# A hybrid decoder block: mixing weight tiles cast in DRAM first, loaded and stored by SyncE

## The edit

The 15 later tiles are cast from float32 to bf16 by DMAs from DRAM to DRAM (`wmb`), one in every fourth attention step from step 3 to 59. In the second half SyncE loads the bf16 tiles, and it does all 20 stores to `wsd`. The sums of the 15 tiles come one step later after the tile's start (6, 7, 9, 10 in place of 5, 6, 8, 9). The semaphores `ws0` to `ws2` count the new loads (5 x 16 = 80 each), and `small` takes the place of `hTd`.

```diff
+                                ('wmb', [20, 128, 2048], BF16), ...
@@ waits of TensorE on shared semaphores
-            E.wait_ge(self.sem('hTd'), 32)
+            E.wait_ge(self.sem('small'), 112)
-                E.wait_ge(self.sem('ws%d' % q), 32)
+                E.wait_ge(self.sem('ws%d' % q), 32 + (80 if q < 3 else 0))
@@ pool, value projection
-                if self.early_sum(g, 0):
-                    self.pool_wstore(E, self.early_sum(g, 0)[0])
@@ pool, attention
                 at = gp - self.sum_start(j)
-                if at == 0:
-                    self.pool_wload(E, j)
-                elif at in (5, 6, 8, 9):
-                    self.pool_wsum(E, j, (5, 6, 8, 9).index(at))
-                elif at == 10:
-                    self.pool_wstore(E, j)
+                if gp == 4 * (j - EARLY) + 3:
+                    self.pool_wcast(E, j)
+                if at in (6, 7, 9, 10):
+                    self.pool_wsum(E, j, (6, 7, 9, 10).index(at))
@@
+    def pool_wcast(self, E, j):
+        E.dma_start(out=self.io['wmb'][j], in_=self.io['wmix'][TILES[j]].rearrange('p q k n -> p (q k n)')
+                    ).then_inc(self.sem('wmc'), 16)
@@ sp, value projection, per chunk c
+            for j in range(3):
+                if EARLY_SUM[j] in range(self.v_group(c, 0), self.v_group(c + 1, 0) if c < 8 else 0):
+                    self.sp_wstore(E, j)
         self.sp_brow(E, 1)
+        self.sp_wstore(E, 3)
         self.sp_vt(E, 0)
+        self.sp_wstore(E, 4)
@@ sp, attention, at the end of the iteration of head hi
+            for gp in range(16 * hi, 16 * hi + 16):
+                for j in range(EARLY, 20):
+                    if gp == self.sum_start(j) + 10:
+                        self.sp_wstore(E, j)
+                    if gp == self.sum_start(j):
+                        self.sp_wload(E, j)
@@
+    def sp_wload(self, E, j):
+        if j == EARLY:
+            for q in (5, 6, 7):
+                self.wait_free(E, ('ada', q))
+        E.wait_ge(self.sem('wmc'), 16 * (20 - EARLY))
+        E.wait_ge(self.sem('wsto%d' % (j % 3)), 16 * (j // 3))
+        E.dma_start(out=self.wsum_of(j)[:, 0:4].rearrange('p q k n -> p (q k n)'), in_=self.io['wmb'][j]
+                    ).then_inc(self.sem('ws%d' % (j % 3)), 16)
+
+    def sp_wstore(self, E, j):
+        E.wait_ge(self.sem('wsum'), 4 * j + 4)
+        E.dma_start(out=self.io['wsd'][TILES[j]], in_=self.wsum_of(j)).then_inc(self.sem('wsto%d' % (j % 3)), 16)
```

More of the change, by code:

```diff
@@ L75, in dram @@
                                 ('vd', [N_HEADS, 128, 32, 128], BF16), ('od', [4, 128, S], BF16),
-                                ('w1b', [8, 128, 4096], BF16), ('w2b', [16, 128, 2, 1024], BF16)):
+                                ('wmb', [20, 128, 2048], BF16), ('w1b', [8, 128, 4096], BF16), ('w2b', [16, 128, 2, 1024], BF16)):
             io[name] = nc.dram_tensor(name, list(shape), dt, kind='Internal').ap()
@@ L497, in pe_product @@
             if q < 6:
-                E.wait_ge(self.sem('ws%d' % q), 32)
+                E.wait_ge(self.sem('ws%d' % q), 32 + (80 if q < 3 else 0))
             if NQ <= q < NQ + 3:
-                E.wait_ge(self.sem('ws%d' % ((tiles[0] - 12) // 2)), 64)
+                E.wait_ge(self.sem('ws%d' % ((tiles[0] - 12) // 2)), 64 + (80 if tiles[0] < 18 else 0))
             if q >= NQ and q % 4 == (NQ + 3) % 4:
-                E.wait_ge(self.sem('ws%d' % ((tiles[0] - 12) // 2)), 64 + 32 * ((t + 1) // 2))
+                E.wait_ge(self.sem('ws%d' % ((tiles[0] - 12) // 2)), 64 + 32 * ((t + 1) // 2) + (80 if tiles[0] < 18 else 0))
         if bank == 'B':
@@ L1830, in pool_wload @@
             E.wait_ge(self.sem('modc'), 2)
-        if j == EARLY:
-            for q in (5, 6, 7):
-                self.wait_free(E, ('ada', q))
         if j >= 3:
@@ L1836, in pool_wload, with wl_done @@
         E.dma_start(out=self.wsum_of(j)[:, 0:4], in_=self.io['wmix'][TILES[j]]).then_inc(self.sem('wl%d' % (j % 3)), 16)
-    def pool_wstore(self, E, j):
-        E.wait_ge(self.sem('wsum'), 4 * j + 4)
-        E.dma_start(out=self.io['wsd'][TILES[j]], in_=self.wsum_of(j)).then_inc(self.sem('wsto%d' % (j % 3)), 16)
+    def pool_wcast(self, E, j):
+        E.dma_start(out=self.io['wmb'][j], in_=self.io['wmix'][TILES[j]].rearrange('p q k n -> p (q k n)')
+                    ).then_inc(self.sem('wmc'), 16)
+    def wl_done(self, E, j):
+        if j < EARLY:
+            E.wait_ge(self.sem('wl%d' % (j % 3)), 16 * (j // 3 + 1))
+        else:
+            E.wait_ge(self.sem('ws%d' % (j % 3)), 16 * ((j - EARLY) // 3 + 1))
     def pool_wsum(self, E, j, i):
@@ L1847, in pool_wsum @@
         if i == 0:
-            E.wait_ge(self.sem('wl%d' % (j % 3)), 16 * (j // 3 + 1))
+            self.wl_done(E, j)
             E.tensor_tensor(out=s1, in0=a21, in1=a22, op=ALU.add).then_inc(done, 1)
@@ L2051, in sp @@
                     self.wait_free(E, ('xT', 0, kp))
-                E.dma_start(out=io['hTd'], in_=self.h_chunk(0)).then_inc(sem('hTd'), 16)
+                E.dma_start(out=io['hTd'], in_=self.h_chunk(0)).then_inc(sem('small'), 16)
             if c:
@@ L2087, in sp @@
         E.wait_ge(sem('hb'), 256)
-        E.wait_ge(sem('hTd'), 16)
-        E.dma_start(out=self.hc, in_=io['hTd']).then_inc(sem('hTd'), 16)
+        E.wait_ge(sem('small'), 96)
+        E.dma_start(out=self.hc, in_=io['hTd']).then_inc(sem('small'), 16)
         for w in (4, 8):
```

## What the kernel has to compute

```python
# D=1024, S=4096 per core, 12 heads of 128 in groups of window/dilation (128,1), (512,4), (2048,16)
mod = silu(c) @ w_ada + b_ada            # shift1, scale1, gate1, shift2, scale2, gate2
h = rmsnorm(x, g_mix) * (1 + scale1) + shift1
q, k, v, cb, cc, cx, g_a, g_b = split(h @ w_in)
y_attn = merge(dilated_window_attention(q, k, v)) @ w_branch_attn
y_conv = (cb * causal_conv3(cc * cx)) @ w_branch_conv
x = x + gate1 * ((sigmoid(g_a + ba) * y_attn + sigmoid(g_b + bb) * y_conv) @ w_out)
h2 = rmsnorm(x, g_mlp) * (1 + scale2) + shift2
x = x + gate2 * (relu(h2 @ w_mlp_in)**2 @ w_mlp_out)
out = rmsnorm(x, g_final)
```

## Where the time went without the edit

| what | before |
|---|---|
| time, median of 3 runs | 2291.86 us (2291.72 to 2328.53) |
| time of the profiled execution | 2295.23 us |
| its span, slowest core (core 0) | 2293.7 us |
| spans of the 8 cores | 2280.4 to 2293.7 us |
| granted clock of the cores | 0.994 to 0.997 |
| PE busy | 2197.1 us (96%) |
| DVE, ACT, POOL busy | 1492.3 (65%), 1055.4 (46%), 821.9 us (36%) |
| DMA | 415.53 MB, 181 GB/s |

### One profiled run, no edit

The page is one execution under the profiler, slowest core; times in us unless marked ns, Lnnn a source line. Parts: engine busy times, 40 slices in busy tenths (PEclk is TensorE's granted clock), DMA queues, the critical chain, the costliest instruction groups (busy, mean ns, idle before and its releaser), DMA issues.

```text
span 2293.7 us, 42667 instructions; the slowest of 8 cores (2280.4 to 2293.7 us)
## 1 busy us (share of the span) xinstructions
PE 2197.1 (96%) x13127; PEld 1278.0 (56%) x13324; DVE 1492.3 (65%) x2098; ACT 1055.4 (46%) x1871; POOL 821.9 (36%) x905
## 2 busy tenths in 40 slices
PE   4999999999998999998999999999999999999998
PEld 3555555555554888885666666644444444444443
DVE  4654256777777788886666666687566675555564
ACT  2652255655563333342455555468788771111111
POOL 0011297756532677763111111200000123444443
PEclk9999999999999999999999999999999999999999
DMA  9978547477866679667555554555656555444442
GB/s 263 258 227 238 163 138 208 127 181 206 206 156 191 183 149 160 132 200 253 168 184 184 184 184 152 186 207 160 169 137 148 184 175 211 182 167 183 166 165 111
DMA packets 128020, 415.53 MB, mean 181 GB/s; under 512 B 11316, under 2 KB 61620, under 8 KB 107448
## 3 DMA queue, kind: packets, MB, share of 16 engines
q1 hardware_dynamic: 104904, 319.45, 42.8%
q0 software_dynamic: 21168, 90.19, 18.1%
q10 hardware_dynamic: 1728, 3.15, 0.4%
HBM read 314.17 MB, written 155.19 MB: 205 GB/s over the span
## 4 chain that ended last, share of the span: by engine, by line
PE 87%; DMA 5%; DVE 3%; issue 3%; ACT 1%; POOL 1%; SPq 0%; DVEq 0%; ACTq 0%; POOLq 0%
PE ps L511 18%; PE ps L633 17%; PE ps L607 16%; PE ps L380 13%; PE ps L253 6%; PE ps L525 4%; PE ps L566 4%; DMA big<-x 3%; PE ps L532 2%; PE ps L447 1%; DMA big<-hTd 1%; PE ps L406 1%; PE ps L421 1%; DMA big<-wsd 1%; PE ps L579 1%
## 5 line engine op out<-in xcount | busy, mean ns | idle before, releaser
L511 PE MATMUL ps<-big 128*128 128x256 bf16 x4144 | 465.2, 273 | 9.4 <-DVE big L1150 4.2
L511 PEld LDWEIGHTS ps<-big 128*128 128x128 bf16 x4144 | 403.5, 98 | 71.1 <-issue 17.8
L607 PE MATMUL ps<-big 128*128 128x512 bf16 x1756 | 386.3, 379 | 5.6 <-DVE big L1599 1.5
L633 PE MATMUL ps<-big 128*128 128x512 bf16 x1756 | 385.4, 379 | 3.9 <-DVE big L1642 1.1
L380 PE MATMUL ps<-big 128*128 128x512 bf16 x1484 | 353.4, 380 | 3.0 <-issue 0.2
L607 PEld LDWEIGHTS ps<-big 128*128 128x128 bf16 x1792 | 174.6, 98 | 216.4 <-issue 7.7
L633 PEld LDWEIGHTS ps<-big 128*128 128x128 bf16 x1792 | 175.2, 98 | 213.9 <-issue 2.9
L380 PEld LDWEIGHTS ps<-big 128*128 128x128 bf16 x1536 | 143.2, 98 | 144.4 <-issue 2.7
L2025 POOL TENSOR_TENSOR big<-big 128x512 bf16<-128x512 f32 x64 | 85.6, 1338 | 352.8 <-DVE big L1208 352.6
L1348 DVE TENSOR_TENSOR big<-ps,big 128x384 f32<-128x384 f32 (+1 forms) x192 | 121.1, 631 | 131.7 <-PE ps L408 131.7
L253 PE MATMUL ps<-big 128*128 128x512 bf16 x748 | 173.6, 386 | 12.4 <-DVE big L1308 4.9
(11 more groups left out here) (187 smaller groups left out, 3265.3 us busy)
## 6 DMA issues: line engine op xcount, KB each, us to landing
big<-x SPq DMA_DIRECT2D x64, 512.0 KB, 7.1
fd<-big SPq DMA_DIRECT2D x128, 256.0 KB, 3.1
big<-fd SPq DMA_DIRECT2D x32, 1024.0 KB, 7.0
big<-wsd SPq DMA_DIRECT2D x34, 896.0 KB, 8.0
big<-hsd SPq DMA_DIRECT2D x15, 1792.0 KB, 14.4
big<-w_ada SPq DMA_DIRECT2D x24, 1024.0 KB, 8.6
wsd<-big POOLq DMA_DIRECT2D x20, 1024.0 KB, 8.5
x1s<-big SPq DMA_DIRECT2D x32, 512.0 KB, 4.6
```

The lines of the kernel that those rows point to most:

```text
L511: mm = E.matmul(self.psf(b)[:, s * 256:(s + 1) * 256], lhsT=self.ws[tiles[s]][:, wi, k, :], rhs=h[:, hi, k, :], start=first and s == 0 and ...
L607: mm = E.matmul(self.psf(b), lhsT=self.w1t[q][:, wi, k, c * 128:(c + 1) * 128], rhs=h[hi][:, k, :], start=first and k == 0, stop=k == 3, s ...
L633: mm = E.matmul(self.psf(b), lhsT=rows[:, j, :], rhs=self.w2t[q][:, c, wi, :], start=first and j == 0, stop=j == 15, skip_group_check=True)
```

## On the chip

Run time went up by 0.66%.

| what | before | after |
|---|---|---|
| time, median (lowest to highest) | 2291.57 us (2289.83 to 2328.53), 6 runs | 2306.41 us (2304.68 to 2308.03), 6 runs |
| time of the profiled execution | 2295.23 us | 2304.73 us |
| spans of the 8 cores | 2280.4 to 2293.7 us | 2291.8 to 2303.2 us (slowest: core 6) |
| mean of the 8 spans | 2286.7 us | 2297.5 us |

The kernel is slower: ratio 1.0066, 95% interval 1.0054 to 1.0079. The two traces are 10.8 us apart in the mean of the cores; the medians of the times are 14.8 us apart, in part because the profiled execution before was itself 3.7 us above its median.

The account below looks back on a forecast made before the run. The prediction took TensorE to set the time from about 160 to 660 us. At most 5.8 + 1.7 = 7.5 us could come back, some 4 to 5 us were taken, giving 2287 us, between 2280 and 2295.

Parts of the forecast that it names:

- The casts fall into a stretch where the DMA share is 0.41 to 0.67, so they find room: Attention's first half: the 15 added casts, about 15 MB in all, fit into free DMA capacity; no time charged.
- Eleven microseconds of GpSimd's time come back, off the path: GpSimd, about 160 to 660 us: 35 DMAs fewer, 15 casts more, 20 x 0.57 = 11 us back, off the path.
- Most of GpSimd's 29.0 us of waiting for tiles should go: Tile sums in the second half: half-megabyte bf16 loads and sums one step later remove most of the 29.0 us.
- At most 7.5 us come back, some 4 to 5 of them: TensorE: 5.8 us of waits for pair sums plus 1.7 us of lower clock; the slowest core gets 4 to 5.
- The main way to a slower kernel: SyncE's in-order queue: 15 loads each stall TensorE 2.4 us, 36 us less 5.8, giving 2322 us; no separate chance.

## Review

### Why the prediction was wrong

Forecast was 2287 us, within 2280 to 2295; measured were 2306.41 us against 2291.57, a ratio of 1.0066 (1.0054 to 1.0079). The main cause is the fifteen casts themselves, all issued by GpSimd in the first 60 of the 192 attention steps. Added alone to the kernel before, they took it from 2293.5 to about 2310 us; the changed kernel without them ran at 0.9989 (0.9968 to 1.0009) of the kernel before. They cost in two ways:

- Their bytes hold up a load on the path, about 11 us. In steps 32 to 48 SyncE loads the conditioning weights w_ada half by half, and GpSimd makes rows of them that TensorE takes in at step 48; before the change the last of these rows was ready 4.8 to 6.1 us early, depending on the core. With the casts the slowest of these loads landed after 18.4 to 27.9 us in place of 12.3 to 14.5, GpSimd's longest wait for one was 16.1 to 17.5 us in place of 4.0 to 5.4, depending on the core, and TensorE stood 8.2 us at step 48 (mean of the cores) and then worked at half the full clock, 0.50 or 1.2 GHz, for about 5 us (on the slowest core). Steps 48 to 72 took 71.3 us; with a sixteenth of the bytes in each cast they took 60.4, and the difference is the 11 us. Whether the bytes hold up the load by the time of the DMA engines or by the traffic of the DRAM is not separated.
- Their issue delays GpSimd where it has no idle time, about 5.6 us. From step 0 to 48 the kernel took 125.5 us with the casts, 125.4 with casts of a sixteenth of the bytes, and 121.9 without casts; from 48 to 72 the small casts cost 2.1 us more (60.4 against 58.3). In the first head it is 0.6 us for each cast; later the loss does not go by their number, and why is left open.

By marks that both traces have (TensorE's sums of the conditioning rows at steps 48 and 72 and the first product of the mixers behind the attention), 2.8 and 12.9 us were lost against the kernel before up to steps 48 and 72, and 5.0 us came back behind them.

Step by step:

- The casts fall into a stretch where the DMA share is 0.41 to 0.67, so they find room: this is the step that failed. A mean share over 80 us says that bytes fit in, not that a transfer with a deadline still lands in time. The share in 320 to 400 us rose to 0.86, and in 400 to 410 us TensorE had 2 us of work, because one load of w_ada had landed late. The room was there at other steps: with the same casts kept away from steps 12 to 49 the ratio was 1.0015 (1.0005 to 1.0026) and no core had the wait.
- Eleven microseconds of GpSimd's time come back, off the path: the count was taken over the whole stage, though the instructions leave one half and join the other. In the first head GpSimd makes a pair sum (of probability blocks, for which TensorE waits in every step) every 2.53 us without a gap, where TensorE's steps in a later head take 2.28 us, and a cast makes one such interval 3.12 us. The share of 36% for the span hides this. It is the second term that the sum lacked.
- Most of GpSimd's 29.0 us of waiting for tiles should go: it did not: 30.1 us are left, in four waits in place of eight, of which three took 4.3 to 14.6 us. The loads that ended these three stood in SyncE's queue right behind a store that was itself late, and landed after 10.0 to 13.7 us; half the bytes did not help there.
- At most 7.5 us come back, some 4 to 5 of them: the traces show 5.0 us from step 72 to the mixers. The size agrees, but the mechanism is shown for half of it. From the score product of step 104 to that of step 112 every core takes 18.2 us in the five kernels in which SyncE loads and stores the tiles, and 19.4 to 21.2 us in the two in which GpSimd does; against the kernel before that is 2.4 us. The rest is not shown to come from it: over the whole half the kernel before with the casts alone gains 1.5 us, and the kernels with SyncE's loads 1.0 to 5.0. Lower granted clocks and waits for other tiles fall differently in each trace.
- The main way to a slower kernel was seen in SyncE's order, each load stalling TensorE by 2.4 us: SyncE's order does delay loads, but the kernel with all of SyncE's work and no casts is not slower, so this was the wrong rival; the right one was a collision of the casts with w_ada, for which GpSimd already waited 4.1 us in the trace of before.

The Trainium skill, "Trainium Kernel Development and Optimization", section "Key Constraints", says that DMAs issued from SyncE, ScalarE and GpSimd run on the same 16 DMA engines and interleave. The trace agrees: with casts on GpSimd's queue the slowest load of w_ada in that stretch on SyncE's took 27.1 us to land instead of 14.1, in the slowest core of each profile. The Trainium skill, "DMA: Bandwidth & Descriptors", section "Queues, rings and completion order", says that each DMA engine takes turns between the queues packet by packet. From this one could expect that casts of large packets crowd out SyncE's queue, and that smaller packets would help; the measurement does not bear that out for this kernel: with 1872 packets, as the profile counts them, in place of 752 for the same bytes the queue's share was 36.8% against 36.2%, and the ratio to the kernel before 1.0081 (1.0063 to 1.0099).

Not tried: taking w_ada ahead of the next head's values in SyncE's queue, and giving the casts to steps 32 to 47, in which GpSimd makes no pair sums, with w_ada loaded earlier.

### What to carry to other kernels

Before moving a large transfer into a stretch with free DMA capacity, look for the loads that are waited for there at all, even by an engine off the path (here 4.1 us of GpSimd's), and follow who waits for that engine next: 12 us more of waiting in GpSimd used up the 5.8 us by which the row had been early and reached TensorE as 8 us of standing and 5 us of work at the lower clock. Read an engine's load per step of the loop in that stage, from its timeline, and not from its share of the span: GpSimd, busy 36% of the span, had no gap in the first head, and 0.56 us of issue there made a step 0.59 us longer.

### What the runs showed of the hardware

- A DMA of 1 MB read and 0.5 MB written from DRAM to DRAM with a cast landed after 5.5 to 13.8 us (median 9.4) in the attention's first half (284 to 441 us), and took GpSimd 0.55 us to issue, the same as one of a sixteenth of the bytes (0.57 us).
- Between 275 and 400 us GpSimd's queue took 36.2% of the DMA engines' time for 6.82 MB written and SyncE's 38.2% for 14.58 MB; cutting its bytes into 1872 packets instead of 752 changed the share to 36.8% and brought no gain in time (1.0081 against 1.0066 of the kernel before). Without casts GpSimd's queue took 7.7% for 1.57 MB, and SyncE's moved 18.18 MB in the same stretch at 45.4%.
- While TensorE stood for 8.4 us the granted clock fell from 1.00 to 0.50, and after the pause TensorE worked at 0.50 from 408.0 us until between 412 and 413 us (0.79 in that microsecond), then at 1.00; the kernel before had 1.00 in 400 to 420 us. Eight products took 3.07 us at the lower level and 1.73 us at the upper.
